# Three transposes of each mixer step as DMA transposes, the scaling of the transposed x on one engine, and y's transposes at the end of the step

**Profiler page.** The page is one execution under the profiler, slowest core; times in us unless marked ns, Lnnn a source line. Parts: engine busy times, 40 slices in busy tenths (PEclk is TensorE's granted clock), DMA queues, the critical chain, the costliest instruction groups (busy, mean ns, idle before and its releaser), DMA issues.

```text
span 2626.2 us, 50874 instructions; the slowest of 8 cores (2618.2 to 2626.2 us)
## 1 busy us (share of the span) xinstructions
PE 2385.0 (91%) x14486; PEld 1177.1 (45%) x14486; DVE 1874.2 (71%) x3832; ACT 1527.8 (58%) x3289; POOL 1130.1 (43%) x1542
## 2 busy tenths in 40 slices
PE   1888879999999999999999994799999999999997
PEld 1334434444544544454545553344444444444443
DVE  3566647777777777777777774588787878778785
ACT  1666646666666676666666664365564646465462
POOL 2122044444443444344434442355554554645554
PEclk9898889999999999999999996899999999999999
DMA  9897222334421222110000025321112010211101
GB/s 177 161 157 142 64 88 40 58 59 77 77 47 28 50 49 43 32 41 33 32 18 34 33 73 171 105 81 65 65 41 73 33 73 28 79 34 64 49 33 49
DMA packets 75538, 174.38 MB, mean 66 GB/s; under 512 B 7465, under 2 KB 44841, under 8 KB 74578
## 3 DMA queue, kind: packets, MB, share of 16 engines
q1 hardware_dynamic: 48274, 128.10, 14.4%
q0 software_dynamic: 26992, 43.03, 12.7%
HBM read 180.03 MB, written 51.40 MB: 88 GB/s over the span
## 4 chain that ended last, share of the span: by engine, by line
PE 63%; DVE 14%; ACT 9%; issue 9%; DMA 2%; POOL 2%; DVEq 1%; ACTq 0%; another core or an unknown queue 0%; POOLq 0%; SPq 0%
PE bank L997 21%; PE bank L803 14%; PE bank L1009 12%; ACT P L1030 2%; DVE mrow L1557 2%; DVE bank L1552 2%; DMA w_ga<-w_ada 2%; DVE ya L1633 2%; ACT sq L1030 2%; PE bank L744 2%; ACT L1030 2%; PE bank L726 1%; PE bank L906 1%; PE bank L824 1%; DVE stats L1418 1%
## 5 line engine op out<-in xcount | busy, mean ns | idle before, releaser
L997 PE MATMUL bank<-h2T,w_up 128*128 128x512 bf16 x2816 | 613.5, 380 | 19.8 <-DVE acc L1749 13.9
L997 PEld LDWEIGHTS bank<-h2T,w_up 128*128 128x128 bf16 x2816 | 275.3, 98 | 356.1 <-issue 28.1
L1009 PE MATMUL bank<-w_down_sb,fbuf 128*128 128x512 bf16 x1408 | 307.6, 379 | 0.1
L1030 ACT ACTIVATE acc<-bank,cb,cw 128x512 f32<-128x512 f32 x352 | 272.9, 781 | 35.7 <-POOL fbuf L1966 34.0
L1746 DVE SCALAR_TENSOR_TENSOR acc<-bank,cw,acc 128x511 f32<-128x511 f32 x352 | 261.5, 743 | 43.9 <-ACT acc L1030 36.7
L1749 DVE SCALAR_TENSOR_TENSOR acc<-bank,cw,acc 128x510 f32<-128x510 f32 x352 | 263.4, 748 | 37.0 <-DVE acc L1746 0.5
L1826 POOL TENSOR_TENSOR rn<-mv,small 128x1 f32<-128x1 f32 x162 | 40.1, 247 | 525.2 <-DVE mv L1423 524.3
L1966 POOL TENSOR_TENSOR fbuf<-acc,acc 128x512 bf16<-128x512 f32 x176 | 223.9, 1272 | 31.0 <-ACT acc L1030 26.3
L1009 PEld LDWEIGHTS bank<-w_down_sb,fbuf 128*128 128x128 bf16 x1408 | 136.9, 98 | 161.4 <-issue 0.6
L1030 ACT ACTIVATE halo<-bank 128x2 f32<-128x2 f32 x352 | 60.4, 172 | 221.7 <-PE bank L997 160.6
L1552 DVE COPY_PREDICATED bank<-cst,bank 128x256 f32<-128x256 int32 x264 | 110.9, 420 | 109.8 <-PE bank L906 109.7
(11 more groups left out here) (251 smaller groups left out, 4796.5 us busy)
## 6 DMA issues: line engine op xcount, KB each, us to landing
xr<-x_main SPq DMA_DIRECT2D x33, 512.0 KB, 5.3
s_x<-xr SPq DMA_DIRECT2D x33, 512.0 KB, 3.8
xa<-s_x SPq DMA_DIRECT2D x33, 512.0 KB, 3.5
xb<-s_x SPq DMA_DIRECT2D x32, 512.0 KB, 3.4
out<-xb SPq DMA_DIRECT2D x32, 512.0 KB, 2.6
xr<-x_pre SPq DMA_DIRECT2D x31, 512.0 KB, 8.2
s_up<-w_up POOLq DMA_DIRECT2D x8, 1408.0 KB, 17.7
w_up<-s_up SPq DMA_DIRECT2D x11, 1024.0 KB, 9.7
```

The lines of the kernel that those rows point to most:

```text
L997: m = te.matmul(bk[:, :], lhsT=w_up[c // 4][:, kc, (c % 4) * 128:(c % 4 + 1) * 128], rhs=h2T[:, kc, :], start=(kc == 0), stop=(kc == KC - 1))
L1009: m = te.matmul(bk[:, :], lhsT=fbuf[:, kk, s * 128:(s + 1) * 128], rhs=w_down[:, kk, half * 512:(half + 1) * 512], start=(kk == 0), stop=( ...
L1030: ac.activation(out=out, in_=in_, func=func, **kw).then_inc(s.sem, s.up(*event))
```

**Old kernel.**

- time, median of 3 runs: 2634.57 us (2630.47 to 2637.1)
- the profiled execution: its time, span of its slowest core (3): 2627.74 us, 2626.2 us
- whole span, busy: PE, DVE, ACT, POOL: 91%, 71%, 58%, 43%
- chain that ended last: PE, DVE, ACT, issue, DMA: 63%, 14%, 9%, 9%, 2%
- 1000 to 1100 us (mixer steps), busy: PE, DVE, ACT, POOL: 96.41, 72.49, 68.60, 48.48 us of 100
- the same stretch: granted PE clock, DMA share: 1.00, 0.22
- 600 to 700 us (mixer steps): PE busy, clock, DMA share: 96.90 us, 1.00, 0.38
- 900 to 1300 us: products of line 957, 16 in each step: 176, so 11 steps of 36.4 us

**Task.**

```python
h = layer_norm(x) * (1.0 + scale1) + shift1
proj = h @ w_in[l]                                  # 6416 columns
qa, ka, va, ra, lra, qb, kb, vb, gates = split(proj)
o_a = gla_chunked(qa, ka, va, log_a)                # q_mid, k_mid: q and k times exp of gate sums
y_a = rms_norm(o_a, g) * silu(ra)
y_b = swa_with_sinks(partial_rope(qb), partial_rope(kb), vb, sinks)
y  = sigmoid(g_A) * y_a + sigmoid(g_B) * y_b
x  = layer_norm_affine(ALPHA * x + gate1 * (y @ w_o), ln1_g, ln1_b)
# then h2, w_up, causal conv of 3, GELU * value, w_down, second layer norm
```

**Patch.** Normed x (from block 1 on), the window-attention queries, and the linear-attention queries and keys (now one tile qk) are transposed from SBUF to SBUF by three DMA transposes a step, issued by SyncE between the store and the load of that step. The 24 products with an identity and their copies out of PSUM are gone. ScalarE alone scales and shifts the eight blocks of transposed x, in place, in two halves after the two "ga" units; before, ScalarE and VectorE did four each from PSUM. y's eight transposes go last in the step, in bank 6 instead of 4. At the start of a step "A" now comes ahead of both "wo" units.

```diff
-PE_STEP = [("kqT", "t", 0), ("lra", "s", 0), ("sc", "t", 0), ("wo", "w", 0), ("kv", "s", 0), ("A", "t", 0), ("wo", "w", 1), ("U", "t", 0), ("sc", "t", 1),
+PE_STEP = [("lra", "s", 0), ("sc", "t", 0), ("kv", "s", 0), ("A", "t", 0), ("wo", "w", 0), ("wo", "w", 1), ("U", "t", 0), ("sc", "t", 1),
...
-           ("ga", "s", 0), ("ga", "s", 1), ("xT", "n", 0), ("gb", "s", 0), ("y", "t", 0), ("gb", "s", 1)]
+           ("ga", "s", 0), ("ga", "s", 1), ("gb", "s", 0), ("gb", "s", 1), ("y", "t", 0)]
-ACT_STEP = [("kqT", "t", 0), ("lra", "s", 0), ("sc", "t", 0), ("kv", "s", 0), ("v", "s", 0), ("sc", "t", 1), ("z", "s", 0), ("v", "s", 1), ("ln1", "w", 0),
+ACT_STEP = [("lra", "s", 0), ("sc", "t", 0), ("kv", "s", 0), ("v", "s", 0), ("sc", "t", 1), ("z", "s", 0), ("v", "s", 1), ("ln1", "w", 0),
...
-            ("swaT", "s", 0), ("ga", "s", 0), ("ga", "s", 1), ("xT", "n", 0), ("gb", "s", 0), ("y", "t", 0), ("gb", "s", 1)]
+            ("swaT", "s", 0), ("ga", "s", 0), ("xT", "n", 0), ("ga", "s", 1), ("xT", "n", 1), ("gb", "s", 0), ("gb", "s", 1), ("y", "t", 0)]
...
-        qm = r2.put("qm", [128, 512], BF16)
-        km = r2.put("km", [128, 512], BF16)
+        qk = r2.put("qk", [128, 2, 512], BF16)
+        qm, km = qk[:, 0, :], qk[:, 1, :]
...
-            for s in range(2, NSUB):
+            def turn_q(s):
+                sy.wait_ge(g_qtm.sem, g_qtm.of(s))
+                sy.wait_ge(a_qtm.sem, a_qtm.of(s, 1))
+                if s:
+                    sy.wait_ge(p_mix.sem, p_mix.of("sc", s - 1, 3))
+                sy.dma_start_transpose(out=qT[:, :, :], in_=qtm[:, :, :].rearrange("p a d -> p (a d)")).then_inc(d_qT.sem, d_qT.landed(s))
+            def turn_x(n):
+                sy.wait_ge(a_xn.sem, a_xn.of(n))
+                if n >= 2:
+                    sy.wait_ge(p_mix.sem, p_mix.of("gb", n - 2, 1))
+                else:
+                    sy.wait_ge(p_pre.sem, p_pre.of("G", NG - 1, 7))
+                sy.dma_start_transpose(out=hTs[n % 2][:, :, :], in_=xn[:, :]).then_inc(d_xT.sem, d_xT.landed(n))
+            def turn_qk(t):
+                sy.wait_ge(v_km.sem, v_km.of(t))
+                if t:
+                    sy.wait_ge(p_mix.sem, p_mix.of("o", t - 1, 1))
+                sy.dma_start_transpose(out=kqT[:, :, :], in_=qk[:, :, :].rearrange("p a b -> p (a b)")).then_inc(d_kq.sem, d_kq.landed(t))
+            for s in range(NSUB):
...
-                store_x1(s - 2)
-                if s + 2 < NSUB:
+                if s >= 2:
+                    store_x1(s - 2)
+                turn_q(s)
+                if s + 1 < NSUB:
+                    turn_x(s + 1)
+                turn_qk(s)
+                if s >= 2 and s + 2 < NSUB:
                     load_x(s + 2)
...
-                bkb = take(4, ("y", t), a_yT, t)[:, :].bitcast(BF16)
+                bkb = take(6, ("y", t), a_yT, t)[:, :].bitcast(BF16)
...
             def xT(n, a):
+                if n:
+                    after(d_xT, n)
+                    for kc in range(4 * a, 4 * a + 4):
+                        act(hTs[n % 2][:, kc, :], hTs[n % 2][:, kc, :], AF.Identity, a_hT, *((n,) if kc == 7 else (n, kc)),
+                            scale=modcol[:, 1, kc:kc + 1], bias=modcol[:, 0, kc:kc + 1])
+                    return
```

More of the change, by code:

```diff
@@ L124, in mix_steps @@
     return out
-PE_STEP = [("kqT", "t", 0), ("lra", "s", 0), ("sc", "t", 0), ("wo", "w", 0), ("kv", "s", 0), ("A", "t", 0), ("wo", "w", 1), ("U", "t", 0), ("sc", "t", 1),
+PE_STEP = [("lra", "s", 0), ("sc", "t", 0), ("kv", "s", 0), ("A", "t", 0), ("wo", "w", 0), ("wo", "w", 1), ("U", "t", 0), ("sc", "t", 1),
            ("v", "s", 0), ("z", "s", 0), ("v", "s", 1), ("sc", "t", 2), ("o", "t", 0), ("qb", "s", 0), ("qb", "s", 1), ("pt", "t", 0), ("D", "s", 0),
            ("sc", "t", 3), ("q", "s", 0), ("k", "s", 0), ("pv", "t", 0), ("r", "s", 0), ("pt", "t", 1), ("r", "s", 1), ("pv", "t", 1), ("swaT", "s", 0),
[1 row of a table removed]
-ACT_STEP = [("kqT", "t", 0), ("lra", "s", 0), ("sc", "t", 0), ("kv", "s", 0), ("v", "s", 0), ("sc", "t", 1), ("z", "s", 0), ("v", "s", 1), ("ln1", "w", 0),
[1 row of a table added]
+ACT_STEP = [("lra", "s", 0), ("sc", "t", 0), ("kv", "s", 0), ("v", "s", 0), ("sc", "t", 1), ("z", "s", 0), ("v", "s", 1), ("ln1", "w", 0),
             ("sc", "t", 2), ("qb", "s", 0), ("qb", "s", 1), ("o", "t", 0), ("D", "s", 0), ("ln", "n", 0), ("sc", "t", 3), ("r", "s", 0), ("r", "s", 1),
-            ("swaT", "s", 0), ("ga", "s", 0), ("ga", "s", 1), ("xT", "n", 0), ("gb", "s", 0), ("y", "t", 0), ("gb", "s", 1)]
-DVE_STEP = [("sc", "t", 0), ("wo", "w", 0), ("A", "t", 0), ("wo", "w", 1), ("kv", "s", 0), ("sc", "t", 1), ("U", "t", 0), ("ln1", "w", 0), ("sc", "t", 2),
+            ("swaT", "s", 0), ("ga", "s", 0), ("xT", "n", 0), ("ga", "s", 1), ("xT", "n", 1), ("gb", "s", 0), ("gb", "s", 1), ("y", "t", 0)]
+DVE_STEP = [("sc", "t", 0), ("A", "t", 0), ("wo", "w", 0), ("wo", "w", 1), ("kv", "s", 0), ("sc", "t", 1), ("U", "t", 0), ("ln1", "w", 0), ("sc", "t", 2),
             ("z", "s", 0), ("ln", "n", 0), ("qb", "s", 0), ("pt", "t", 0), ("qb", "s", 1), ("D", "s", 0), ("o", "t", 0), ("sc", "t", 3), ("q", "s", 0),
-            ("k", "s", 0), ("pv", "t", 0), ("pt", "t", 1), ("pv", "t", 1), ("xT", "n", 0), ("ga", "s", 1)]
+            ("k", "s", 0), ("pv", "t", 0), ("pt", "t", 1), ("pv", "t", 1), ("ga", "s", 1)]
 POOL_STEP = [("kv", "s", 0), ("ln1", "w", 0), ("ln", "n", 0), ("qb", "s", 1), ("D", "s", 0), ("y", "t", 0), ("ga", "s", 1)]
@@ L160 @@
 LAST, PREV = NSUB - 1, NSUB - 2
-PE_TURN = [("kqT", LAST, 0), ("sc", LAST, 0), ("wo", PREV, 0), ("A", LAST, 0), ("wo", PREV, 1), ("sc", LAST, 1), ("fxT", -1, 0), ("sc", LAST, 2), ("o", LAST, 0), ("fhalo", 0, 0),
+PE_TURN = [("sc", LAST, 0), ("wo", PREV, 0), ("A", LAST, 0), ("wo", PREV, 1), ("sc", LAST, 1), ("fxT", -1, 0), ("sc", LAST, 2), ("o", LAST, 0), ("fhalo", 0, 0),
            ("fxT", 0, 0), ("pt", LAST, 0), ("fhalo", 0, 1), ("sc", LAST, 3), ("fxT", 0, 1), ("pv", LAST, 0), ("fxT", 0, 2), ("fhalo", 0, 2), ("pt", LAST, 1),
            ("fxT", 0, 3), ("pv", LAST, 1), ("fup", 0, 0), ("fup", 0, 1), ("y", LAST, 0), ("fup", 0, 2), ("wo", LAST, 0), ("wo", LAST, 1), ("fup", 0, 3), ("fup", 0, 4)]
-ACT_TURN = [("kqT", LAST, 0), ("sc", LAST, 0), ("fln", -1, 0), ("sc", LAST, 1), ("ln1", PREV, 0), ("fln", 0, 0), ("sc", LAST, 2), ("fxT", -1, 0), ("o", LAST, 0),
+ACT_TURN = [("sc", LAST, 0), ("fln", -1, 0), ("sc", LAST, 1), ("ln1", PREV, 0), ("fln", 0, 0), ("sc", LAST, 2), ("fxT", -1, 0), ("o", LAST, 0),
             ("fxT", 0, 0), ("sc", LAST, 3), ("fln", 0, 1), ("fln", 0, 2), ("fxT", 0, 2), ("fln", 0, 3), ("fup", 0, 0), ("fup", 0, 1), ("y", LAST, 0),
@@ L447, in build @@
                                     "cast_up", "cast_down"))
+        d_xT, d_kq, d_qT = sig("d_xT"), sig("d_kq"), sig("d_qT")
         d_rowb = [sig("d_rowb%d" % i) for i in range(2)]
@@ L460, in build @@
         p_pre, p_mix, p_ffn = sig("p_pre"), sig("p_mix"), sig("p_ffn")
[L462 to L465, removed]
+        a_silc, a_trig, a_xn, a_hTp, a_lraP, a_z, a_w, a_kTM, a_GT, a_U, a_hT, a_lra, a_v, a_kv, a_qtm, a_P, a_es, a_E, a_e, a_sq, \
+            a_rms, a_kT, a_sil, a_RA, a_SB, a_yT, a_h2T, a_halo, a_acc, a_gelu, a_norm = (
+            sig("a_" + n) for n in ("silc", "trig", "xn", "hTp", "lraP", "z", "w", "kTM", "GT", "U", "hT", "lra", "v", "kv", "qtm", "P",
+                "es", "E", "e", "sq", "rms", "kT", "sil", "RA", "SB", "yT", "h2T", "halo", "acc", "gelu", "norm"))
         v_c, v_sc, v_ang, v_row, v_one, v_stat, v_hTp, v_ls, v_scan, v_tot, v_kout, v_s0, v_G, v_Gb, v_GT, v_hT, v_ropek, v_ropeq, v_cp, v_m, v_AT, v_U, \
@@ L812, in lra @@
                 te.wait_ge(a_hT.sem, a_hT.of(s))
-                te.wait_ge(v_hT.sem, v_hT.of(s))
+                if s == 0:
+                    te.wait_ge(v_hT.sem, v_hT.of(s))
                 for kc in range(KC):
@@ L861, in D_ @@
                 done(m, p_mix, "D", s, 1)
[L863 to L869, removed]
             def A_(t, a):
                 bk = take(7, ("A", t), v_AT, t)
-                te.wait_ge(a_kqT.sem, a_kqT.of(t))
+                te.wait_ge(d_kq.sem, d_kq.of(t))
                 for h in range(4):
-                    m = te.matmul(bk[:, h * 128:(h + 1) * 128], lhsT=kqT[:, h, :], rhs=kqT[:, 4 + h, :], start=True, stop=True)
+                    m = te.matmul(bk[:, h * 128:(h + 1) * 128], lhsT=kqT[:, 4 + h, :], rhs=kqT[:, h, :], start=True, stop=True)
                 done(m, p_mix, "A", t)
@@ L894, in o_ @@
                         te.matmul(oap, lhsT=AT[:, h, :], rhs=va[t % 2][:, h * 256:(h + 1) * 256], start=True, stop=False)
-                        m = te.matmul(oap, lhsT=kqT[:, 4 + h, :], rhs=Tm[:, h, :], start=False, stop=True)
+                        m = te.matmul(oap, lhsT=kqT[:, h, :], rhs=Tm[:, h, :], start=False, stop=True)
                     done(m, p_mix, "o", t, i)
@@ L900, in sc @@
                 if u == 0:
-                    te.wait_ge(a_qT.sem, a_qT.of(t))
```

(20 more changed lines are left out.)

**Effect.** New time over old: 1.0113, so slower.

The changed kernel is slower: 2668.97 us (median of 6 runs), against 2635.84 us for the kernel before in runs on the same chip; the ratio is 1.0113, 95% interval [1.0091, 1.0136]. Ratios here are of undisturbed runs alone; some of the runs behind the medians fell into a state in which the clock of some cores is lower. The profiled execution took 2667.66 us, on core 3 as before, with a span of 2666.0 us.

A forecast was written before the change was run, and what follows sets the result against it. PE was taken to bound the mixer steps: about 45 us saved over 33 steps, less 10 us for casts and y's copy, leaves about 35 us, so 2599 us, range 2578 to 2670.

The forecast's parts named there:

- What bounds the mixer steps, and what the removed transposes are worth: Mixer steps: PE is the limit, busy 96.41 us of 100; removing three transpose groups saves 1.35 us a step, about 45 us.
- How fast a DMA transpose lands: Three 256 KB DMA transposes a step: estimated 4 to 7 us each, from a plain 512 KB load landing in 5.3 us.
- The price of the casts: Steps with a weight cast: transposes share DMA engines with 1408 KB taking 17.7 us; 10 us off the gain, y's copy included.
- the slack of 8.1 us: Transpose of normed x: x is written by 1009.31, and ACT wants the transposed tile at 1017.44, after its first "ga" unit.
- The other half of the term, y's copy close to "wo": y's copy now sits closer to "wo"; its cost shares the 10 us taken off the gain with the casts.
- A few us more cost ACT's slack before they cost PE: Transposed x: "lra" uses it only at 1023.32, so landing a few us later costs ACT's slack before PE.
- The strongest way to the other side: x's transpose takes 17.7 us like a cast; "lra" starts 8 us later in 19 steps, 152 us less 45, ending near 2740 us.

**Why the prediction was wrong.**

The forecast was 2599 us, faster by about 35; measured was 2668.97 against 2635.84 us, slower by 1.1%. The main cause is that GpSimd's casts of 1408 KB (feed-forward weights, HBM to HBM), each issued some 5 us ahead of the DMA transpose of x, make that transpose land in 11.9 us instead of 3.2, and ACT and then PE wait for it: with nothing changed but the casts issued later in the step, the kernel took 2607.75 us, a ratio to before of 0.9921 instead of 1.0113. The numbers of steps below are of core 3, the slowest.

**What bounds the mixer steps, and what the removed transposes are worth: right.** The forecast said that PE bounds a step and that three groups of eight transposes are worth 1.35 us of it. In the 22 steps without a large cast the changed kernel gains 1.2 us each (801.6 us against 827.8 for the 22), and with the casts moved out of the way the eight other steps gain 1.4 each (292.7 us against 304.2). The forecast took a step to be 36.4 us; it was 37.6, which the sum does not use.

**How fast a DMA transpose lands: right in kind, and faster than estimated.** The estimate was 4 to 7 us. Away from the large casts the transposes of x and of the linear-attention queries and keys land in 3.1 to 3.2 us for 256 KB, and that of the window-attention queries in 5.2 us beside casts of 512 KB and 3.3 us without a cast (a plain load of 512 KB: 4.0). The Trainium skill, Advanced Engine Details and Errata, section X-Bar Transpose (TRN2), says that transpose DMAs are as fast as regular ones; these rows do not contradict that, though no run here transposes 512 KB.

**The price of the casts: the step that failed.** The forecast saw that transposes and casts share the DMA engines and took 10 us off the gain for that and for y's copy together. The casts alone cost 53 us: the eight steps with a cast of 1408 KB take 345.7 us, and 292.7 us with the casts issued later (35 to 53 us less, by core). In such a step x is normed at 635.37, SyncE issues its transpose 1.5 us later, behind that of the queries, it lands some 12 us after that, about when the cast does, and ACT wanted the tile at 643.15; the slack of 8.1 us that the forecast read is used up, and ACT waits 5.7 us on average in each of the eight steps. Such a step takes 43.2 us instead of the 38.0 of the kernel before. That the casts are the cause is shown: issuing them later changes 1.0113 to 0.9921, while the same move in the kernel before does nothing (0.9995). How much of x's delay is sharing with the cast, and how much is standing in SyncE's queue behind the queries' transpose, which the same cast delays to 12.9 us, is not shown; no run issues x's transpose first. The Trainium skill, DMA: Bandwidth & Descriptors, section Rules for kernel authors, says that DMAs issued from SP, ACT and GpSimd run on the same 16 DMA engines and interleave; the trace agrees, with 11.9 us beside the cast against 3.1 us away from it. The other half of the term, y's copy close to "wo", cost nothing in the quiet steps: PE starts "wo" without a wait there.

**"A few us more cost ACT's slack before they cost PE": wrong.** ACT walks its list in order. While it waits for x it does not empty the second "ga" bank behind, and DVE and GpSimd wait in turn (7.4 and 6.2 us in a step with a large cast, 1.2 us each in a quiet one). PE, whose "lra" needs the scaled x, stands for 4.6 of ACT's 5.7 us. Then PE's granted clock is at the lower of its two levels for some 5 us (0.50 in the 5 us behind a stand of 5.03 us; a mean of 0.91 in the stretch with these casts, 1.00 before the change and again with the casts issued later). That adds to what the wait itself costs: such a step is 7 us longer than a quiet one, of which the stand is 4.6.

**The strongest way to the other side: the right mechanism, too often.** The forecast's counter-case was a transpose of x that lands as late as a cast, at 8 us in each of 19 steps. Of the 19 casts only the eight of 1408 KB do harm, at 5.2 us a step net of the gain; the eleven of 512 KB land in 7.1 us, and x's transpose beside them in 3.2.

**The first step: put at nothing.** In mixer step 0, which has no cast, the transposes stand in SyncE's list behind the loads of w_o, which wait for GpSimd, so x's transpose is issued 19.6 us after x is normed, and the step takes 59.7 us instead of 45.0. Issuing the three transposes ahead of the last four loads, on top of late casts, takes the kernel from 2607.75 to 2592.07 us; 11 us of that lie in the first two steps. With both placements mended the ratio is 0.9861 [0.9838, 0.9883], or about 37 us: close to the 35 us that were forecast. Its gain of 40.9 us in steps 2 to 31, 1.36 each, is what the removed transposes were reckoned to be worth; that the whole comes so near to 35 is partly luck, since the 10 us taken off stood for casts and y's copy, which cost nothing in this kernel.

With casts and SyncE's order as in the change and only x transposed by PE again, the kernel takes 2615.45 us (ratio 0.9946), and the eight steps take 296.6 us though the other two transposes still land in about 10 us; so x, with the least slack, carries the loss beside the casts.

Of the 39.8 us by which the two profiled spans differ on core 3, 6.2 lie before the mixers and 5.4 behind their last step's start. No run isolates these. Within each of the two executions the start of the mixers differs by up to 13 us from core to core, so the first is within that scatter. The second is not: behind the last step's start every core is longer than before the change, by 2 to 6 us, and why stays open.

**What to carry to other kernels.**

Before work is moved to the DMA queues, list for each transfer when its input is ready, when its result is first used, and what else is on the DMA engines in between. Here a large transfer issued just ahead of one with little slack cost more than the move saved, and moving the large one was free, since nobody waited for it. Read the issuing engine's list as well: a transfer that stands behind waits for something unrelated is late however fast it is. When an in-order engine waits for a DMA, count everything behind it in its list, not its own idle time.

**What the runs showed of the hardware that had not been expected.**

- A DMA transpose beside a cast holds the issuing engine as well. SyncE's instruction for the transpose of x lasted 9.1 to 10.9 us beside each of the eight casts of 1408 KB, that for the queries 2.9 to 3.8 us beside each of the eleven casts of 512 KB, and all three 1.2 to 1.5 us in steps 21 to 32, which have no cast. Whether SyncE's queue was full or the DMA engines served the cast first was not tried.
- ACT's scaling of a 128x128 bf16 block takes 483 ns from SBUF in place (256 blocks of the changed kernel), against 462 ns from PSUM (four blocks in the same trace; 463 ns in the kernel before), so nothing is gained there by leaving PSUM.
- Mending the first step showed the low clock again: step 0 became 16.0 us shorter (58.4 to 42.4), and the next step 5.0 us longer, with a granted clock of 0.77 (0.90 before that edit) and no wait for a transpose. PE's busy time in that next step rose by 4.4 us (34.6 to 38.9); GpSimd's work on the last blocks of w_o also moved into it, and no run separates the two.
